# The order of the first loads in a gated two-branch encoder layer, with ScalarE copying the first transposed tiles

**Profiler page.** How to read it: one execution, slowest core, us unless ns; L and a number is a source line. 1 busy time by engine, 2 the same in 40 slices (tenths; PEclk the granted TensorE clock), 3 DMA queues, 4 the chain that set the end, 5 groups by cost and what they waited for, 6 DMA issues and landing times.

```text
span 765.2 us, 13043 instructions; the slowest of 8 cores (762.6 to 765.2 us)
## 1 busy us (share of the span) xinstructions
PE 750.8 (98%) x4344; PEld 378.1 (49%) x4344; DVE 355.4 (46%) x619; ACT 250.7 (33%) x505; POOL 343.2 (45%) x521
## 2 busy tenths in 40 slices
PE   6899999999999999999999999999999999999997
PEld 5774444444444444454545545455455555554444
DVE  4664666675422211555556555564642212224554
ACT  3422444433211111333334333333322111115553
POOL 6232555649443333342445526556572342211544
PEclk9999999999999999999999999999999999999999
DMA  9988897959984554846637465383747456207733
GB/s 186 218 114 151 98 167 139 159 101 138 170 134 65 80 86 60 139 83 108 99 61 119 84 106 88 64 118 67 131 91 97 56 75 78 43 1 196 167 110 124
DMA packets 63970, 83.61 MB, mean 109 GB/s; under 512 B 30625, under 2 KB 34337, under 8 KB 63906
## 3 DMA queue, kind: packets, MB, share of 16 engines
q0 software_dynamic: 29152, 48.31, 46.7%
q1 hardware_dynamic: 34754, 34.47, 17.2%
HBM read 115.25 MB, written 9.26 MB: 163 GB/s over the span
## 4 chain that ended last, share of the span: by engine, by line
PE 97%; DVE 1%; issue 1%; DMA 1%; ACT 0%; DVEq 0%; ACTq 0%; SPq 0%
PE ps L600 77%; PE ps L785 8%; PE ps L832 7%; PE ps L731 2%; PE ps L838 2%; DMA vT<-g_pre 1%; PE ps L571 1%; PE ps L868 0%; PE ps L487 0%; DVE hA L575 0%; DVE sg L850 0%; DVE qT L853 0%; DVE vT L464 0%; DVE hb L558 0%; DVE x1T L819 0%
## 5 line engine op out<-in xcount | busy, mean ns | idle before, releaser
L600 PE MATMUL ps<-hB,w 128*128 128x512 bf16 (+1 forms) x840 | 146.1, 326 | 0.0
L600 PE MATMUL ps<-hA,w 128*128 128x512 bf16 (+1 forms) x880 | 134.5, 309 | 4.3 <-issue 2.8
L600 PE MATMUL ps<-hB,hA 128*128 128x512 bf16 (+1 forms) x696 | 122.6, 326 | 0.0
L600 PEld LDWEIGHTS ps<-hB,w 128*128 128x128 bf16 x840 | 71.1, 98 | 65.9
L600 PEld LDWEIGHTS ps<-hA,w 128*128 128x128 bf16 x880 | 70.4, 98 | 64.0 <-issue 5.0
L600 PE MATMUL ps<-hA,mT 128*128 128x512 bf16 x432 | 95.4, 379 | 0.0
L764 DVE SCALAR_TENSOR_TENSOR tA<-tA,ps 128x512 f32<-128x512 f32 (+1 forms) x40 | 24.3, 607 | 141.2 <-PE ps L600 141.2
L600 PEld LDWEIGHTS ps<-hB,hA 128*128 128x128 bf16 x696 | 59.2, 98 | 55.2
L767 POOL TENSOR_TENSOR mT<-tA,tB 128x512 bf16<-128x512 f32 (+1 forms) x40 | 44.0, 1108 | 89.4 <-DVE tB L764 88.9
L705 POOL TENSOR_TENSOR sp<-X 128x526 f32<-128x526 f32 (+1 forms) x40 | 39.9, 997 | 75.7 <-ACT X L689 75.5
L761 ACT ACTIVATE tA<-ps 128x512 f32<-128x512 f32 (+1 forms) x40 | 21.3, 533 | 154.5 <-PE ps L600 144.7
(11 more groups left out here) (109 smaller groups left out, 860.0 us busy)
## 6 DMA issues: line engine op xcount, KB each, us to landing
w<-w_in POOLq DMA_DIRECT2D x72, 256.0 KB, 7.7
hA<-w_in POOLq DMA_DIRECT2D x29, 256.0 KB, 7.4
mT<-w_in POOLq DMA_DIRECT2D x27, 256.0 KB, 7.2
hA<-x SPq DMA_DIRECT2D x10, 512.0 KB, 4.6
y<-hA SPq DMA_DIRECT2D x10, 512.0 KB, 5.0
wo<-x SPq DMA_DIRECT2D x9, 512.0 KB, 8.4
wpg<-x SPq DMA_DIRECT2D x8, 512.0 KB, 15.6
w<-w_b_out POOLq DMA_DIRECT2D x15, 256.0 KB, 5.8
```

Of the source, the lines that this page charges most:

```text
L600: ins_ = e.matmul(bk.ap[:, parts[0]:parts[1]], lhsT=w.ap[:, kk, :], rhs=act(kk), start=(kk == 0), stop=(kk == 7))
```

**Starting point.**

| what | value |
|---|---|
| time, median of 3 runs | 766.29 us |
| profiled execution | 766.69 us |
| its span, slowest core | 765.2 us |
| PE busy | 750.8 us, 98% |
| DVE, ACT, POOL busy | 355.4, 250.7, 343.2 us |
| PE's share of the chain that ended last | 97% |
| a tile of x; a weight | 512.0 KB; 256.0 KB written as bf16 |

**Reference program.**

```python
def _layer(x, p, ...):
    h = rmsnorm(x, g_pre)
    xa, ba, ca, za, xb, zb, ga, gb = split(h @ w_in)        # 8 x 1024 columns
    ya = ((ba * (conv_b + conv3(ca * xa))) * silu(za)) @ w_a_out
    d  = trailing_mean(xb, windows (2, 4, 8, 16)) - xb
    yb = (((d @ w_grp) * pool_scale) * silu(zb)) @ w_b_out
    m  = sigmoid(ga) * ya + sigmoid(gb) * yb
    x1 = x + rmsnorm(m @ w_o, g_post)
    return x1 + (p @ w_ple) * sigmoid(x1 @ w_pgate), ...    # and the new conv and pool tails
```

**Change tried.** The first four x tiles are issued at once; all weights of j = 0 and 1 now wait until the load of tile 1 has ended (before: none for j = 0, the pow of tile 0 for j = 1). The load of x4 waits for the second weight, those of x5 to x7 for the fifth. The copies of the first four transposed tiles go to ScalarE. The pow of tiles 0 to 3 gets a key ahead of the weights' issues. The buffers of hb are widened, and g is spread with one row of ones and one of g, so that two memsets (128x1024 and 128x128) go. MB_X is the size of a load in the scheduler's simulation.

```diff
@@ -26,6 +26,7 @@
 DMA_START = 2.6
 DMA_TAIL = 0.7
 MM = 0.2157
+MB_X = 0.43
 
 
 def mm_us(n):
@@ -461,9 +462,7 @@
         OP('pool', f_idf2, 0.3, -30.8, ins=[idf], outs=[idf], tag='idf2')
         OP('dve', lambda e, d: d(e.tensor_copy(out=ident_b[:], in_=idf.ap[:, 128:256])), 0.3, -49.0, ins=[idf], outs=[res("ident")], tag='ident')
         
-        OP('dve', lambda e, d: d(e.memset(vT_[:].bitcast(F32)[:, 0:1024], 0.0)), 0.6, -60.0, outs=[res("vT_reg")], tag='grow0')
-        OP('dve', lambda e, d: d(e.memset(ones[:], 0.0)), 0.2, -47.0, outs=[res("ones")], tag='ones')
-        OP('dve', lambda e, d: d(e.memset(ones[0:1, :], 1.0)), 0.1, -46.9, ins=[res("ones")], outs=[res("ones")], tag='ones1')
+        OP('dve', lambda e, d: d(e.memset(ones[0:1, :], 1.0)), 0.1, -47.0, outs=[res("ones")], tag='ones')
 
         def f_c(e, d):
             e.memset(epsc[:], EPS)
@@ -537,15 +536,16 @@
         norm_ops = []
         early_tr = []
 
-        def norm(tl, key, key_load, pe_tr, load_after=(), hbs=None, hold=0.0, loaded=None):
+        def norm(tl, key, key_load, pe_tr, load_after=(), hbs=None, hold=0.0, loaded=None, ev='dve', mb=0.524):
             gi = tl.gi
             half = tl.blk.half
             hb = Buf(hbs or [p_hb], f"hb{gi}")
+            pk = -60.0 + gi if gi < 4 else key + 0.3
             if loaded is not None:
                 x, o = loaded
             else:
                 x = Buf([p_x], f"x{gi}")
-                o = OP('sp', lambda e, d: d(e.dma_start(out=x.ap, in_=xd[tl.row:tl.row + 128, :])), 0.42, key_load, opens=[x], dma=0.524,
+                o = OP('sp', lambda e, d: d(e.dma_start(out=x.ap, in_=xd[tl.row:tl.row + 128, :])), 0.42, key_load, opens=[x], dma=mb,
                        after=load_after, tag=f'ldx{gi}', seq='x' if gi < 8 else None)
             tl.load = o
             OP('act', lambda e, d: d(e.activation(out=hb.ap[:], in_=x.ap, func=AF.Square, accum_out=stats[:, gi, 0:1])), 1.25, key + 0.1, hold=hold,
@@ -553,7 +553,7 @@
             OP('act', lambda e, d: d(e.activation(out=stats[:, gi, 1:2], in_=stats[:, gi, 0:1], func=AF.Identity, bias=epsc[:, 0:1], scale=1.0 / D)),
                0.39, key + 0.2, ins=[res(f"st0_{gi}"), res("consts")], outs=[res(f"st1_{gi}")], tag=f'ms{gi}')
             tl.pow = OP('pool', lambda e, d: d(e.tensor_tensor(out=stats[:, gi, 2:3], in0=stats[:, gi, 1:2], in1=mhalf[:, 0:1], op=ALU.pow)),
-               0.57, key + 0.3, ins=[res(f"st1_{gi}"), res("consts")], outs=[res(f"st2_{gi}")], tag=f'pow{gi}')
+               0.57, pk, ins=[res(f"st1_{gi}"), res("consts")], outs=[res(f"st2_{gi}")], tag=f'pow{gi}')
             for h in range(2):
                 o = OP('dve', lambda e, d, h=h: d(e.scalar_tensor_tensor(
                     out=hb.ap[:, h * 512:(h + 1) * 512], in0=x.ap[:, h * 512:(h + 1) * 512], scalar=stats[:, gi, 2:3],
@@ -572,8 +572,12 @@
                     d(ins)
                 o = OP('pe', f_tr, 0.6, key + 0.5, ins=[hb, res("ident")], opens=[tb], tag=f'tr{gi}')
                 tl.done_r = hreg(tl)
-                OP('dve', lambda e, d: d(e.tensor_copy(out=hv[:, :, tl.rel:tl.rel + 128], in_=tb.ap[:].bitcast(BF16).rearrange("p (k c) -> p k c", k=8))),
-                   0.7, key + 0.6, ins=[tb], outs=[hreg(tl)], tag=f'ev{gi}')
+                if ev == 'act':
+                    OP('act', lambda e, d: d(e.copy(out=hv[:, :, tl.rel:tl.rel + 128], in_=tb.ap[:].bitcast(BF16).rearrange("p (k c) -> p k c", k=8))),
+                       1.1, key + 0.6, ins=[tb], outs=[hreg(tl)], tag=f'ev{gi}')
+                else:
+                    OP('dve', lambda e, d: d(e.tensor_copy(out=hv[:, :, tl.rel:tl.rel + 128], in_=tb.ap[:].bitcast(BF16).rearrange("p (k c) -> p k c", k=8))),
+                       0.7, key + 0.6, ins=[tb], outs=[hreg(tl)], tag=f'ev{gi}')
                 if hbs is not None:
                     early_tr.append(o)
             else:
@@ -861,17 +865,17 @@
 
 
         x0 = Buf([p_x], "x0")
-        x0_load = OP('sp', lambda e, d: d(e.dma_start(out=x0.ap, in_=xd[0:128, :])), 0.42, -39.5, opens=[x0], dma=0.524, tag='ldx0', seq='x')
+        x0_load = OP('sp', lambda e, d: d(e.dma_start(out=x0.ap, in_=xd[0:128, :])), 0.42, -39.5, opens=[x0], dma=MB_X, tag='ldx0', seq='x')
         OP('sp', lambda e, d: d(e.dma_start(out=grow[0:1, :], in_=g_pre[0:1, :])), 0.4, -39.0, outs=[r_vreg], dma=0.02, sem="ld_g", tag='ldg', seq='x')
         gb = [bank(), bank()]
         for h in range(2):
-            OP('pe', lambda e, d, h=h: d(e.matmul(gb[h].ap[:], lhsT=ones[:], rhs=grow[:, h * 512:(h + 1) * 512], start=True, stop=True)),
+            OP('pe', lambda e, d, h=h: d(e.matmul(gb[h].ap[:], lhsT=ones[0:1, :], rhs=grow[0:1, h * 512:(h + 1) * 512], start=True, stop=True)),
                1.7, -30.0 + h, ins=[res("ones"), r_vreg], opens=[gb[h]], tag='gbc_mm')
             OP('dve', lambda e, d, h=h: d(e.tensor_copy(out=gbc[:, h * 512:(h + 1) * 512], in_=gb[h].ap[:])), dve_us(512), -29.0 + h,
                ins=[gb[h]], outs=[res(f"gbc{h}")], tag='gbc_cp')
 
         for n, tl in enumerate(H1.tiles[:4]):
-            norm(tl, -20.0 + n, -38.0 + n + (1.0 if n else -1.5), True, loaded=(x0, x0_load) if n == 0 else None)
+            norm(tl, -20.0 + n, -38.0 + n + (1.0 if n else -1.5), True, loaded=(x0, x0_load) if n == 0 else None, ev='act', mb=MB_X, hbs=[p_hb, p_hq] if n == 3 else None)
         def f_t0(e, d):
             d(e.memset(tails[:], 0.0))
         OP('pool', f_t0, 0.65, -18.0, after=[H1.tiles[1].pow], outs=[res(f"tu{j}") for j in range(8)] + [res(f"tx{j}") for j in range(8)] + [res("tsu"), res("tsx")], tag='tails0')
@@ -910,9 +914,9 @@
             kj = T_P1[0] + j * (2 * PU + 1.8)
             if j == 0:
                 for jj in range(2):
-                    load_p1(0, jj, -32.0 + 10 * jj, [p_w, p_wm], [H1.tiles[0].pow] if jj else ())
+                    load_p1(0, jj, -32.0 + 10 * jj, [p_w, p_wm], [H1.tiles[1].load])
                 for n, tl in enumerate(H1.tiles[4:]):
-                    norm(tl, -10.0 + n, -32.0 + n, True, hbs=[p_hq])
+                    norm(tl, -10.0 + n, -32.0 + n, True, hbs=[p_hq, p_hb], load_after=[w_ops[(0, 0, 1 if n == 0 else 4)]])
             elif j > 1:
                 load_p1(0, j, -32.0 + 10 * j if j < 3 else kj - 40.0, [p_w, p_wm] if j < 6 else [p_wm, p_w])
             if j % 2 == 0:
```

**Forecast.** TensorE was taken to bound the kernel, with transfers limiting its start, the only place to win; 6 us at the sixth weight and 2 us at g, less 2 us for the second block's wait, gave minus 6 us: 760 us (754.5 to 765.5).

**Outcome.** The edit hardly moved the run time (+0.34%).

The kernel takes 768.73 us (median of 10 runs), before 765.99 us in the same comparison: ratio 1.0034, interval 1.0024 to 1.0044. It is slower, by about 2.7 us, where 760 us was forecast. In three of the ten runs of each kernel the chip was in a slower state (793.6 us and more); the ratio compares the others.

The account below looks back on a forecast made before the run.

Parts of the forecast that it names:

- The start is bounded by the transfers: Kernel start, before about 28 us: transfers are the limit, DMA share full from 7.35 us; only there can time be won.
- five x tiles instead of eight ahead of the sixth weight, so 6 us won: First-block loads: 11 transfers at an estimated 1.8 us each bring the sixth weight from about 28 to about 22 us.
- The 28 us: When the sixth weight was taken to come in the kernel before; the change was to bring it to about 22 us.
- 2 us for the wait of the second block: Second block: x5 to x7 land near 28 us, TensorE waits again; 2 us taken off the gain.
- The slower way that the forecast had named: Start: held weights come late for the first tiles, x5 to x7 stall the second block; 770 us, slower by over 2%: 0.02.
- The 2 us at g: Start: the g row, issued behind a memset and read at 7.49 us, comes one to two us earlier; counted as 2 us.

**Why the prediction was wrong.**

**The main cause.** The load order made the kernel slower. Put alone into the kernel before (with the pow's earlier key), it costs about 4.4 us (ratio 1.0057, 1.0044 to 1.0071; medians 770.54 against 766.07 us); taken alone out of the changed kernel, the loss shrinks from 2.7 us to 0.7 us (768.73 to 766.80 us). The g row, the earlier pow and the wider buffers, without the order and with the copies on VectorE, change nothing (ratio 1.0000, 0.9991 to 1.0009). The copies on ScalarE may cost the remaining 0.7 us; the intervals do not separate that.

**What was right.** The start is bounded by the transfers, nothing behind the first 65 us moved, and TensorE did get its first block's work earlier: by 28.0 us 178 of the projections' matmuls had started in the mean of the cores, before 138, a lead of about 2.2 us. It comes from x1 to x3, which land by 12.3 us instead of 19.4.

**The step that failed: five x tiles instead of eight ahead of the sixth weight, so 6 us won.** The forecast had the sixth weight come at about 28 us before and at 22 us after. It did neither. In the kernel before it landed at 23.1 to 24.5 us (23.6 in the mean of the cores), and no more than five x tiles went ahead of it there either: x5 landed at 26.6 to 28.9 us, behind it. In the changed kernel it landed at 23.6 to 25.6 us (24.7), so it came 1.1 us later. The 28 us had been read from TensorE's stop of 2.80 us before 27.92 us, but that stop waits for no transfer: the profile puts it down to "issue", time in which the engine waited for nothing that the profile shows. It lies in the middle of a group of eight matmuls, at the same place in the program on the four cores that have it (0.55 to 2.80 us). What makes it stays open. Up to 60 us TensorE waited for a weight on no core of the kernel before. On core 1 of the kernel before (a wait: engine, line, what for, us in total, times, longest; a load: KB and us from issue to landing, of the sixth weight, issued at 4.80 us, and of x5, issued at 5.1 us):

```profile
PE ps L600 <- issue: 2.8, 1, 2.8
```

```profile
w<-w_in POOLq DMA_DIRECT2D x1, 256.0 KB, 18.4
```

```profile
wpg<-x SPq DMA_DIRECT2D x1, 512.0 KB, 23.2
```

The sixth weight on core 4 of the changed kernel, issued at 14.17 us:

```profile
w<-w_in POOLq DMA_DIRECT2D x1, 256.0 KB, 11.1
```

**Where the lead went.** The change deals the same 14 transfers in another order, and what went ahead was paid by those behind: x4 landed 0.7 us later in the mean, x7 2.7 us later (37.2 instead of 34.5 us). TensorE reached x4's tile earlier and stopped for it, 2.1 to 3.5 us on seven of eight cores. Its transposition starts at 31.2 us in the mean instead of 30.3, with 16 more matmuls (0.9 us) already done: the lead is spent, and up to here little is lost. When x4 to x7 were released instead, the weights came late: TensorE waited 2.70 us for the first weight on the slowest core, and the kernel took 768.08 us.

**The term that was mis-sized: 2 us for the wait of the second block.** On the slowest core it was 3.50 us, and behind it came a price that the sum left out: the granted clock fell to 0.50 for a stretch of 4 us and was 0.65 in the next. From x4's transposition to the first matmul with w_grp the three cores at the full clock need 28.4 us, the five where it fell 29.9 to 31.3 us, so the low clock costs these 1.4 to 2.8 us, most on the slowest core. With the load order back (766.80 us) the clock is full everywhere. The slower way that the forecast had named, 770 us by late weights and a second block that stalls, is nearest to what came; but the block stalled for x4, not for x5 to x7, and the first tiles waited for weights on one core only, 0.7 us.

**Loads that wait for each other.** Weights wait for x1, x4 waits for the second weight: on the slowest core 7.08, 6.71 and 9.26 us in series, and x4 is squared at 27.00 us, later than on any core before (23.6 to 26.7 us). A core whose second tile is late is late three times: its x1 came at 9.0 us, 1 to 1.6 us later than on the other cores, and it alone ended at 768.2 us, with the next at 765.0. x4's 9.26 us are not due to the weights of j = 1: with those kept behind x7 it still took 8.85 us, beside the last four weights of j = 0. For 4.0 to 4.5 us after the issue of x4 no packet of it moved on any core, while the weights kept the engines full; why it started so late the traces do not show. Then the two queues shared. On core 4 from 22 to 25 us (queue, packets, MB, share of the 16 engines; q0 has the weights, q1 the x tiles):

```profile
q0 software_dynamic: 140, 0.25, 56.9%
q1 hardware_dynamic: 117, 0.47, 46.4%
```

The Trainium skill, page "DMA: Bandwidth & Descriptors", section "Queues, rings and completion order", says that a DMA engine goes round-robin between the queues that have work, packet by packet. The two shares agree with that; the 4 us before them are not explained by it. No run took the weights away from x4 entirely.

**The 2 us at g did not reach the sum.** The row was read 2.65 us earlier (4.84 against 7.49 us), yet the first projections started at 15.1 us in the mean against 14.2 before. On the slowest core the first one waited for the held weight. On six others the first weight had landed by 14.5 us and x0's copy was done by then too, but TensorE was still in warm-up matmuls: the planned order has 28 of them between x0's transposition and the first projection (1.7 to 2.9 us), 12 before (0.8 us). The eighth core waited 0.47 us for ScalarE's copy. With the old load order and the copies on VectorE the same 28 stood there, and the first projections came no sooner (14.1 to 15.3 us); only on the slowest core did VectorE's order, the scaling of x1 ahead of the copy of x0's tile, hold them longer. No run took the warm-ups out.

**What stays open.** How the loss divides between the two holds: with the weights released the kernel took 767.17 us (1.0015, 1.0005 to 1.0025), with x4 to x7 released 768.08 us (1.0029, 1.0020 to 1.0039), against 1.0034 (1.0024 to 1.0044) with both. Nor does any run hold the clock up through the stop: its part is read by comparing cores, not tried. The order alone costs more than the whole change (ratio 1.0057 against 1.0034, intervals that touch at 1.0044), so the rest of the change may give back up to 2 us once the order is in place; no run shows which part. And 0.4 us of the loss lie outside the spans: time less the longest span is 1.97 us in the mean of the changed kernel's runs and 1.55 us before, which the traces do not explain.

**What to carry to other kernels.**

Before a stop is taken for a wait for a load, look when that load landed: here the sixth weight was there more than 4 us before the end of the stop that was put down to it. Where a stage is bounded by transfers, ask which of them the stage needs last: here dealing the same transfers in another order only moved the wait. A hold that makes one load wait for another puts their latencies in series, and a core that is late at the first is late at each. Price a stop of TensorE with the low clock that may come behind it (here up to 2.8 us), and read a stop on all cores before a gain is taken from one.

**What had not been expected of the hardware.**

The length of a stop does not tell whether the clock falls. In the changed kernel core 0 stopped for 2.34 us before x4's transposition and its granted clock stayed at 1.00, core 5 for 2.42 us and it fell to 0.69 for a stretch. In the kernel before, core 1 stopped for 2.80 us before 27.92 us and its granted clock stayed at 1.00. Core 4 of the same execution waited 2.10 us for a scaled tile before 16.46 us, and this is its next stretch (length, busy per engine, PEclk, DMA share, GB/s):

```profile
16.00:20.00 4.00, 3.45 (x33) 3.24 (x34) 2.42 (x4) 1.90 (x6) 2.71 (x34) 0.57 1.07 193
```

Held loads can leave a hole in the transfers. In the changed kernel on core 4, x tiles flow first and then the weights:

```profile
8.00:10.00 2.00, 2.00 (x15) 1.45 (x15) 0.00 (x0) 0.94 (x1) 0.42 (x1) 1.00 0.81 280
10.00:12.00 2.00, 1.29 (x13) 1.02 (x10) 0.95 (x2) 1.74 (x7) 1.98 (x5) 1.00 0.57 62
12.00:14.00 2.00, 0.59 (x11) 0.62 (x12) 1.36 (x3) 1.04 (x3) 2.00 (x4) 1.00 0.96 122
14.00:20.00 6.00, 5.32 (x88) 4.77 (x86) 4.13 (x7) 3.17 (x5) 6.00 (x12) 1.00 1.06 138
```

At 10 to 12 us the share falls to 0.57 with 62 GB/s: weights have been issued since 9.58 us and their data hardly flow yet. On the other cores the share of these two microseconds is 0.8 to 1.3. The rows also bear out that a weight costs at least as much engine time as an x tile: written at 122 to 138 GB/s with a full share, 0.26 MB takes about 2.0 us at 130 GB/s; 0.52 MB of x at 280 GB/s takes 1.9 us, and that at a share of 0.81. A weight writes half as much as it reads.
